# Low weights of the xbc stage: 768 of 1024 columns of every fourth unit on GpSimd, in place of 256 columns of each unit

## The chip, the core and the metric

The kernel runs on one core of one Trainium2 chip. The metric is the device time of one execution in microseconds. The engines are TensorE (PE, with its weight loads shown as PEld), VectorE (DVE), ScalarE (ACT), GpSimd (POOL) and SyncE (SP), whose queue issues nearly all transfers.

## The reference, cut to what matters

Two decoder layers on a sequence of 256 tokens of width 1024. Each is a half feed-forward, a token mixer, cross-attention on 256 memory tokens, and a second half feed-forward; a norm ends it. The mixer of layer 1 is a Mamba-2 block:

```python
z, xbc, dt = jnp.split(h @ w_in, [D_INNER, D_INNER + SSD_CONV_DIM], axis=-1)
xbc = jax.nn.silu(_causal_depthwise_conv(xbc, conv_kernel) + conv_bias)
xs, bm, cm = jnp.split(xbc, [D_INNER, D_INNER + SSD_GROUPS * D_STATE], axis=-1)
...   # per group g of 8: C B^T with decay, states, y = y_diag + y_off + x * d_skip
y = y.reshape(bsz, seq, D_INNER) * jax.nn.silu(z.astype(f32))
...   # group norm of y
return y.astype(h.dtype) @ w_out
```

The stage at issue computes `xbc = h @ w_in[:, 2048:6144]`, 4096 columns from 1024, together with all of the per-group work that follows it.

## The kernel before, in words

Every float32 product is made of three products of rounded parts: high weight by high input, high weight by low input, low weight by high input. Weights arrive in units of 128x1024 (one block of 128 output columns, eight blocks of 128 rows of the matrix) in four slots of `raw`. For each unit ACT writes the rounded copy `w_hi` (`split` of the scalar block, L412), and then the rest `w_lo = raw - w_hi` is made (`split` of the vector block, L836 by way of L851). A unit is used by 24 matmuls of PE (`unit`, L1449). AHEAD is 3: at step t the engines split unit t + 3.

The xbc stage has 32 units, four for each of eight groups (q = t mod 4 is 0 to 3): B, C and two of x. It is followed by eight steps of the output projection. Every engine runs its own list of steps in its own order, tied by semaphores; within an engine nothing overtakes. A table `due` says at which step each part of the group work falls. What one step of each engine holds:

- PE: the unit; at q = 0 the C B^T product and the transpose of a finished y (`yt`, L1804); at q = 1 the state and y products, then the transposes of x into bank 5 (`xt`, L1832); at q = 3 the product with the old state.
- ACT: `w_hi` of unit t + 3, the first tap of the convolution (L703), silu of the unit before; at q = 2 also `xn` and `xd`, the latter after DVE's `y_add`; squares at q = 1.
- DVE: at q = 1 first `a_rest` (the low part of the transposed y, read from bank 5, `a<-bank,cst,a`); at q = 3 first the scaling of y by its root (L1192); at q = 0 first `yoff`; then its part of `w_lo` (at q = 3 behind the convolution), three taps of the convolution (L839, `acc`), and at q = 1 and 2 the masks `m`, `y_add` and `xs`.
- POOL: its part of `w_lo` (L1416); at q = 0, from step 12 to step 28, the sum of y and `yoff` (L1422) and the product with the gate (L1425); at q = 2 a chain of 14 small operations for the inverse root (L1398 to L1404).

PE's transposes `xt` of step t wait for DVE's `a_rest` of the same step from step 17 on, since both use bank 5:

```python
pe.wait_ge(xbc_ready, 4 * g + 4)
at_least(pe, yt_ready, 2 * (g - 2))
```

`SHARED` (L311) names the units in which POOL makes columns `SHARED_W` to 1024 of `w_lo`, and DVE columns 0 to `SHARED_W`. PE's unit waits for both parts (L1474 to L1476), and so does SP's load of the unit four later into the same slot (L336 to L338). All other units are DVE's alone.

Of the kernel before, what the change touches and what calls it, by code (L numbers as in the profile page):

```python
# [34 lines left out]
GROUPS = 8  # L35
# [9 lines left out]
UNIT_W = KT * P  # L45
DOWN_W = FT // 2 * P
SLOTS = 4
AHEAD = 3
# [30 lines left out]
def plan():  # L79

    first, uses, n, used = {}, {}, 0, [0] * 4
    for name, units, _ in PHASES:
        first[name], uses[name] = n, list(used)
        n += units
        tiles = units // 2 if name[:4] == "down" or name[0] == "v" or name in ("z", "ssd_out") else units if units > 1 else 0
        banks = 2 if name[:4] == "down" else 4
        for b in range(banks):
            used[b] += tiles // banks
    return first, uses, n


def trunk(nc, x_t, mem_t, small, w_gu, w_down, w_conv_in, w_conv_out, w_z, w_xbc, w_dt, w_ssd_out,
          w_q, w_k, w_v, w_o, out_t, rows_d):
    first, uses, n_units = plan()
# [4 lines left out]
    with ExitStack() as ctx:  # L99
# [12 lines left out]
        def sem(name):  # L112
            return ctx.enter_context(nc.semaphore(name))
# [111 lines left out]
        lo_pool = sem("lo_pool")  # L225
# [11 lines left out]
        def at_least(eng, s, value):  # L237

            if isinstance(value, int) and value <= 0:
                return  # L240
            eng.wait_ge(s, value)
# [65 lines left out]

        LATE, LAST_ROOT = 5, 7
        MEM_AGAIN = 36
        SHARED_W = UNIT_W - 256  # L310
        SHARED = range(first["xbc"] + AHEAD, first["xbc"] + 4 * GROUPS)  # L311
        TAIL = {"y": {7: 35}, "zs": {7: 36}, "state": {7: 36}, "y_add": {7: 36}, "yo": {6: 34, 7: 36}, "yoff": {6: 35, 7: 37},
                "square": {6: 36, 7: 38}, "root": {6: 37, 7: 38}, "yn": {5: 35, 6: 37, 7: 38}, "yt": {5: 35, 6: 38, 7: 39}, "a_rest": {5: 36, 6: 39, 7: 40}}
        STEADY = {"cb": 4, "xt": 5, "b_nat": 5, "m0": 5, "m1": 6, "xn": 6, "y": 9, "zs": 9, "state": 10, "y_add": 10, "yo": 11,
# [17 lines left out]
        @block.sync  # L332
        def _(sp):
            def load(n, src, i=0):

                at_least(sp, lo_ready, n - SLOTS + 1 + SLOTS * i)  # L336
                if n - SLOTS in SHARED:
                    sp.wait_ge(lo_pool, n - SLOTS - SHARED[0] + 1)  # L338
                sp.dma_start(raw[:, n % SLOTS, 0:width[n]], src).then_inc(landed[n % SLOTS], 16)

            def load_x(k0, k1):
                sp.dma_start(x[:, k0:k1, :], x_t[:, k0:k1, :]).then_inc(x_in[k0], 16)

            def load_start(w):

                load_x(0, 1)
                load_x(1, 2)
                load_x(2, 4)
                sp.dma_start(raw[:, 1, 0:HALF_W], w[1][:, 0:HALF_W]).then_inc(half_in[1], 16)
                load_x(4, 6)  # L350
                load_x(6, 8)
                sp.dma_start(raw[:, 1, HALF_W:UNIT_W], w[1][:, HALF_W:UNIT_W]).then_inc(landed[1], 16)
                sp.wait_ge(x_in[2], 16)
                for n in range(2, SLOTS):
                    load(n, w[n])
                sp.dma_start(cst[:, C_EYE:C_CONVK], small[:, C_EYE:C_CONVK]).then_inc(eye_in, 16)
                for n in range(SLOTS, 3 * SLOTS):
                    load(n, w[n])
                    if n >= 2 * SLOTS:
                        k0 = 2 * (n - 2 * SLOTS)  # L360
                        sp.dma_start(mem[:, k0:k0 + 2, :], mem_t[:, k0:k0 + 2, :]).then_inc(mem_in, 16)
                sp.dma_start(cst[:, C_CONVK:C_ALL], small[:, C_CONVK:C_ALL]).then_inc(cst_in, 16)

            def load_z():

                for s in range(16):
                    load(first["z"] + s, w_z[s])
                    for g in SPREADS.get(s, ()):
                        if g == 0:
                            sp.wait_ge(rows_out, 16)  # L370
                        source = rows_d[:, HPG * g:HPG * g + HPG, :].rearrange("c h i -> c (h i)")
                        sp.dma_start(decay[:, g], source.unsqueeze(0).broadcast_to((P, 2, HPG * CHUNK))).then_inc(spread_in[g], 16)

            def load_phase(name, w, units):
                n0 = first[name]
                if name == "gu0":
                    load_start(w)
                else:
                    for s in range(SLOTS):
                        load(n0 + s, w[s])  # L380
                if units == 2 * SLOTS or name == "xbc":
                    for s in range(SLOTS, units):
                        load(n0 + s, w[s])
                else:
                    with sp.Fori(3 if name == "gu0" else 1, units // SLOTS) as i:
                        for s in range(SLOTS):
                            load(n0 + s, w[bass.ds(i * SLOTS + s, 1)].rearrange("a p n -> p (a n)"), i)

            sources = {"gu": w_gu, "down": w_down, "q": w_q, "k": w_k, "v": w_v, "o": w_o}
            whole = {"conv_in": w_conv_in, "conv_out": w_conv_out, "xbc": w_xbc, "ssd_out": w_ssd_out}  # L390
            for name, units, _ in PHASES:
                if name == "dt":
                    load(first["dt"], w_dt[0])
                elif name == "z":
                    load_z()
                elif name in whole:
                    load_phase(name, whole[name], units)
                else:
                    load_phase(name, sources[name[:-1]][int(name[-1])], units)
            for c, (c0, c1) in enumerate(OUT_CHUNKS):  # L400
                sp.wait_ge(out_ready, c + 1)
                sp.dma_start(out_t[:, 0, c0:c1], final[:, 0, c0:c1]).then_inc(out_landed, 16)
                if c < len(OUT_CHUNKS) - 1:
                    sp.wait_ge(out_ready_act, c + 1)
                    sp.dma_start(out_t[:, 1, c0:c1], final[:, 1, c0:c1]).then_inc(out_landed, 16)
            sp.wait_ge(out_landed, 16 * 2 * len(OUT_CHUNKS))
# [419 lines left out]
        def _(dve):  # L826
# [18 lines left out]
            def split(n, i=0):  # L845
                if n >= n_units:
                    return
                s = n % SLOTS
                w = SHARED_W if n in SHARED else width[n]
                dve.wait_ge(hi_ready, n + 1 + SLOTS * i)  # L850
# [490 lines left out]
        def _(pool):  # L1341
# [64 lines left out]
            def ssd():  # L1406
# [4 lines left out]
                for t in range(SSD_STEPS):  # L1411
                    if nx + t + AHEAD in SHARED:
                        n = nx + t + AHEAD
                        s = n % SLOTS
                        pool.wait_ge(hi_ready, n + 1)
                        nc.gpsimd.tensor_tensor(w_lo[s][:, SHARED_W:UNIT_W], raw[:, s, SHARED_W:UNIT_W],  # L1416
                                                w_hi[s][:, SHARED_W:UNIT_W].bitcast(F32), ALU.subtract).then_inc(lo_pool, 1)
                    if ("yoff", t) in due and due["yoff", t] < LATE:
# [28 lines left out]
        def _(pe):  # L1447
# [3 lines left out]
            def three(out, lh, ll, rh, rl, start, stop, check=False):  # L1451

                mm(out, lh, rh, start, False, check)
                mm(out, lh, rl, False, False, check)
                return mm(out, ll, rh, False, stop, check)
# [15 lines left out]
            def unit(n, out, blocks, k0, r, start, stop, i=0, ready=None, check=False, part=None):  # L1471

                s = n % SLOTS
                pe.wait_ge(lo_ready, n + 1 + SLOTS * i)  # L1474
                if n in SHARED:
                    pe.wait_ge(lo_pool, n - SHARED[0] + 1)  # L1476
                for k in part or range(blocks):
                    if ready:
                        pe.wait_ge(ready[0], ready[1] + k0 + k + 1)
                    w = slice(k * P, k * P + P)  # L1480
                    ins = three(out[:, 0:SEQ], w_hi[s][:, w], w_lo[s][:, w], r[:, 0, k0 + k, :], r[:, 1, k0 + k, :],
                                start and k == 0, stop and k == blocks - 1, check)
                if k == blocks - 1:
                    ins.then_inc(unit_done, 1)
# [103 lines left out]
            def ffn(f):  # L1588
# [26 lines left out]
                if f == 3:  # L1615
                    whole_tile(n0 + 2 * (KT - 2), free(name, KT - 2, 2))
                    out = free(name, KT - 1, 2)
                    for u in range(2):
                        unit(n0 + 2 * (KT - 1) + u, out, half, u * half, a, u == 0, u == 1)

            def project(name, b, tiles=KT):
                joined = name in ("conv_in", "q0", "q1")
                opening(pair_unit if joined else unit, name, b)
                for t in range(4, tiles):
                    one_unit = pair_unit if joined and t < 3 * KT - 1 else unit
                    one_unit(first[name] + t, free(name, t), KT, 0, h, True, True)
# [321 lines left out]
```

## Time and profile before

| | us |
|---|---|
| median of 3 runs (1278.91 to 1278.95) | 1278.94 |
| the profiled execution | 1279.39 |
| its span, first to last instruction | 1277.6 |
| PE busy in the span | 1268.6 |
| DVE busy | 991.6 |
| ACT busy | 766.2 |
| POOL busy | 263.1 |

A "busy" PE is one with a matmul in flight by the profile's model of its ends. The granted clock of TensorE has mean 0.998 of full speed. The xbc steps take from 808.8 to about 925 us of the span, and the output projection follows to about 971. Durations of instructions that stand behind each other on one engine overlap a little in the records, so that the distance between two starts is what one occupies. A number such as "[0.93 <-POOL ...]" at the end of a row of the timeline is the idle time of the engine before the row and who ended it.

### The profile page before, as it was taken

What the parts mean: (1) busy time and instruction counts of PE and PEld (TensorE: products, weight loads), DVE (VectorE), ACT (ScalarE), POOL (GpSimd) and SP (SyncE); (2) the same over time, 40 slices, a digit from 0 to 9 for tenths busy, and PEclk for the clock granted to TensorE, in tenths of its full rate; (3) what the DMA queues carried; (4) which work ended last, traced back from release to release, by engine and by line L of the source; (5) the groups of instructions that cost most, each with busy time, mean ns of one, the idle gap of its engine ahead of it and who ended that gap; (6) DMA issues with size and microseconds to landing.
All of it is one profiled execution on the core that took longest, in us unless ns stands there. A gap on an engine that the chain in (4) does not pass through costs nothing.

```text
span 1277.6 us, 23174 instructions
## 1 busy us (share of the span) xinstructions
PE 1268.6 (99%) x7882; PEld 1144.5 (90%) x7882; DVE 991.6 (78%) x1573; ACT 766.2 (60%) x1402; POOL 263.1 (21%) x339
## 2 busy tenths in 40 slices
PE   9999999999999999999999999999999999999997
PEld 7888888898899888888888888999999889888887
DVE  6877778897768787768778768989978777787754
ACT  6655654555655556545556456878866656556643
POOL 2433110123002111111111112336621201111111
PEclk9999999999999999999999999999999999999999
DMA  8555645655535556654556647644445554555661
GB/s 274 181 196 194 226 156 169 196 186 175 164 133 182 184 184 210 218 173 151 196 184 213 209 154 257 238 150 144 134 156 175 183 169 142 168 183 193 220 212 46
DMA packets 63093, 232.49 MB, mean 182 GB/s; under 512 B 7024, under 2 KB 8112, under 8 KB 62896
## 3 DMA queue, kind: packets, MB, share of 16 engines
q1 hardware_dynamic: 62224, 229.69, 54.5%
q10 hardware_dynamic: 800, 1.91, 0.4%
q8 instruction: 40, 0.66, 0.2%
q14 instruction: 29, 0.24, 0.1%
HBM read 230.49 MB, written 1.08 MB: 181 GB/s over the span
## 4 chain that ended last, share of the span: by engine, by line
PE 99%; DMA 0%; DVE 0%; issue 0%; ACT 0%; ACTq 0%; DVEq 0%
PE bank L1449 97%; DMA raw<-w_gu 0%; PE bank L1804 0%; PE bank L1832 0%; PE bank L1641 0%; PE bank L1579 0%; PE bank L1859 0%; DVE final L1337 0%; PE bank L1790 0%; ACT w_hi L412 0%; DVE h L839 0%; ACTq L777 0%; DVE w_lo L836 0%; ACTq L776 0%; DVEq L99 0%
## 5 line engine op out<-in xcount | busy, mean ns | idle before, releaser
L836 DVE TENSOR_TENSOR w_lo<-raw,w_hi 128x1024 fp32r<-128x1024 f32 (+3 forms) x403 | 519.6, 1292 | 29.0 <-ACT w_hi L412 28.7
L412 ACT ACTIVATE w_hi<-raw 128x1024 fp32r<-128x1024 f32 (+2 forms) x403 | 442.5, 1099 | 90.3 <-PE bank L1449 83.5
L1449 PE MATMUL bank<-h,w_hi 128*128 128x512 f32 x1744 | 425.7, 391 | 1.0 <-DVE h L839 0.9
L1449 PE MATMUL bank<-a,w_hi 128*128 128x256 f32 (+1 forms) x1878 | 381.5, 324 | 0.2 <-issue 0.2
L1449 PEld LDWEIGHTS bank<-h,w_hi 128*128 128x128 f32 x1744 | 317.7, 188 | 61.3 <-DVE h L839 1.5
L1449 PEld LDWEIGHTS bank<-a,w_hi 128*128 128x128 f32 x1878 | 312.6, 190 | 25.9 <-issue 0.6
L1449 PE MATMUL bank<-a,w_lo 128*128 128x256 f32 x1280 | 256.4, 283 | 0.0
L1449 PEld LDWEIGHTS bank<-h,w_lo 128*128 128x128 f32 x1736 | 228.5, 191 | 11.2
L1449 PE MATMUL bank<-h,w_lo 128*128 128x256 f32 x1736 | 233.7, 282 | 0.0
L412 ACT ACTIVATE corr<-bank 128x256 f32<-128x256 f32 x263 | 99.1, 377 | 207.8 <-PE bank L1449 207.7
L1449 PEld LDWEIGHTS bank<-a,w_lo 128*128 128x128 f32 x1280 | 201.0, 191 | 2.7
L1364 POOL TENSOR_TENSOR a<-t,a 128x256 f32 (+1 forms) x112 | 102.0, 911 | 492.0 <-ACT a L412 492.0
L836 DVE TENSOR_TENSOR t<-bank,corr 128x256 f32<-128x256 f32 x207 | 86.6, 419 | 88.0 <-ACT corr L412 81.4
L1352 POOL TENSOR_TENSOR ssq<-ssq,sq 128x256 f32<-128x256 f32 x51 | 51.2, 1004 | 181.3 <-ACT sq L445 180.5
L836 DVE TENSOR_TENSOR t<-t,rms 128x256 f32<-128x256 f32 x88 | 72.7, 827 | 3.1
L412 ACT ACTIVATE a<-t 128x256 f32 (+1 forms) x116 | 47.6, 412 | 37.0 <-DVE t L836 37.0
L412 ACT ACTIVATE h<-x,cst 128x256 fp32r<-128x256 f32 x64 | 32.3, 509 | 60.9 <-DVE x L836 60.3
L836 DVE TENSOR_TENSOR acc<-bank,corr 128x256 f32<-128x256 f32 x32 | 13.6, 424 | 67.6 <-ACT corr L412 67.6
L839 DVE SCALAR_TENSOR_TENSOR h<-x,cst,h 128x256 fp32r<-128x256 f32 x64 | 51.3, 806 | 8.7 <-ACT h L412 8.7
L1352 POOL TENSOR_TENSOR ssq<-sq 128x256 f32<-128x256 f32 x9 | 10.4, 1158 | 212.7 <-ACT sq L445 212.7
L839 DVE SCALAR_TENSOR_TENSOR acc<-bank,cst,acc 128x253 f32<-128x253 f32 (+2 forms) x96 | 46.0, 480 | 7.1 <-ACT acc L703 4.4
L836 DVE TENSOR_TENSOR t<-t,gate 128x256 f32<-128x256 f32 (+1 forms) x89 | 38.4, 431 | 10.9 <-ACT gate L465 1.9
(201 smaller groups left out, 1041.0 us busy)
## 6 DMA issues: line engine op xcount, KB each, us to landing
raw<-w_gu SPq DMA_DIRECT2D x174, 512.0 KB, 3.5
raw<-w_down SPq DMA_DIRECT2D x64, 704.0 KB, 4.2
raw<-w_xbc SPq DMA_DIRECT2D x32, 512.0 KB, 4.1
raw<-w_conv_in SPq DMA_DIRECT2D x24, 512.0 KB, 3.6
raw<-w_q SPq DMA_DIRECT2D x16, 512.0 KB, 3.5
raw<-w_k SPq DMA_DIRECT2D x16, 512.0 KB, 3.4
raw<-w_v SPq DMA_DIRECT2D x16, 512.0 KB, 3.5
raw<-w_o SPq DMA_DIRECT2D x16, 512.0 KB, 4.0
```

The source lines that it names most:

```text
L412: return nc.scalar.activation(out, in_, ACT.Copy, scale=scale)
L836: return nc.vector.tensor_tensor(out, a, b, op)
L839: return nc.vector.scalar_tensor_tensor(out=out, in0=a, scalar=scalar, in1=b, op0=op0, op1=op1)
L1352: nc.gpsimd.tensor_tensor(ssq[:, :], first_term[:, :], sq[k % 3][:, :], ALU.add).then_inc(ssq_step, 1)
L1364: nc.gpsimd.tensor_tensor(j(a_lo), src, j(a_hi).bitcast(F32), ALU.subtract).then_inc(a_ready, 1)
L1449: return nc.tensor.matmul(out, lhs, rhs, start=start, stop=stop, skip_group_check=check)
```

## The change

`SHARED` is now every fourth unit, from the fifth on (units 4, 8, ..., 28 of the stage, seven of them), and `SHARED_W` is 256: in these units POOL makes 768 columns and DVE 256. In the 22 other units that were shared (3, 5, 6, 7, 9, ..., 31) DVE makes all 1024. Unit t + 3 is split at step t, so the shared units fall on steps 1, 5, ..., 25, all with q = 1. The two counting waits follow the new list.

```diff
-        SHARED_W = UNIT_W - 256
-        SHARED = range(first["xbc"] + AHEAD, first["xbc"] + 4 * GROUPS)
+        SHARED_W = 256
+        SHARED = range(first["xbc"] + 4, first["xbc"] + 4 * GROUPS, 4)
...
                 if n - SLOTS in SHARED:
-                    sp.wait_ge(lo_pool, n - SLOTS - SHARED[0] + 1)
+                    sp.wait_ge(lo_pool, SHARED.index(n - SLOTS) + 1)
...
                 if n in SHARED:
-                    pe.wait_ge(lo_pool, n - SHARED[0] + 1)
+                    pe.wait_ge(lo_pool, SHARED.index(n) + 1)
```

## Rows read from the trace of the kernel before

**Rows 1.** The page: busy time of the engines, and the chain that ended last.
```profile
PE 1268.6 (99%) x7882; PEld 1144.5 (90%) x7882; DVE 991.6 (78%) x1573; ACT 766.2 (60%) x1402; POOL 263.1 (21%) x339
...
PE 99%; DMA 0%; DVE 0%; issue 0%; ACT 0%; ACTq 0%; DVEq 0%
```

**Rows 2.** Groups by shape, 795 to 935 us: busy us, mean ns of one, idle before.
```profile
L836 DVE TENSOR_TENSOR w_lo<-raw,w_hi 128x768 fp32r<-128x768 f32 x29 | 32.4, 1122 | 1.7 <-ACT w_hi L412 1.7
...
L1416 POOL TENSOR_TENSOR w_lo<-raw,w_hi 128x256 fp32r<-128x256 f32 x29 | 26.4, 913 | 45.7 <-ACT w_hi L412 45.5
```

**Rows 3.** Timeline of PE (start us, us): y products and xt transposes, steps 17 to 25.
```profile
872.09 0.63 PE L1832 MATMUL bank<-cst,raw 128*128 128x128 f32 x4
...
885.90 1.89 PE L1449 MATMUL bank<-xn,m 128*128 128x64 f32 x16
887.63 0.61 PE L1832 MATMUL bank<-cst,raw 128*128 128x128 f32 x4
...
903.16 0.61 PE L1832 MATMUL bank<-cst,raw 128*128 128x128 f32 x4
```

**Rows 4.** Timeline of DVE, from the convolution of step 19 to that of step 23.
```profile
881.18 1.51 DVE L839 SCALAR_TENSOR_TENSOR acc<-bank,cst,acc 128x253 f32<-128x253 f32 x3
882.61 1.42 DVE L836 TENSOR_TENSOR w_lo<-raw,w_hi 128x768 fp32r<-128x768 f32 x1
883.95 0.41 DVE L836 TENSOR_TENSOR t<-bank,e_acum 128x256 f32<-128x256 f32 x1
884.28 0.94 DVE L836 TENSOR_TENSOR w_lo<-raw,w_hi 128x768 fp32r<-128x768 f32 x1
885.15 1.50 DVE L839 SCALAR_TENSOR_TENSOR acc<-bank,cst,acc 128x253 f32<-128x253 f32 x3
886.57 0.86 DVE L839 SCALAR_TENSOR_TENSOR a<-bank,cst,a 128x256 fp32r<-128x256 f32 x2
887.35 1.32 DVE L836 TENSOR_TENSOR w_lo<-raw,w_hi 128x768 fp32r<-128x768 f32 x1
888.60 1.50 DVE L839 SCALAR_TENSOR_TENSOR acc<-bank,cst,acc 128x253 f32<-128x253 f32 x3
...
891.07 0.95 DVE L836 TENSOR_TENSOR w_lo<-raw,w_hi 128x768 fp32r<-128x768 f32 x1
893.37 0.68 DVE L836 TENSOR_TENSOR y<-bank,xd 128x512 f32<-128x512 f32 x1
...
895.91 0.62 DVE L1192 TENSOR_SCALAR t<-t,rms_y 128x256 f32<-128x256 f32 x2 [0.93 <-POOL rms_y L1404]
896.67 1.52 DVE L839 SCALAR_TENSOR_TENSOR acc<-bank,cst,acc 128x253 f32<-128x253 f32 x3
```

**Rows 5.** Timeline of POOL in the same stretch.
```profile
882.47 0.74 POOL L1416 TENSOR_TENSOR w_lo<-raw,w_hi 128x256 fp32r<-128x256 f32 x1 [0.83 <-ACT w_hi L412]
884.44 1.38 POOL L1422 TENSOR_TENSOR t<-t 128x256 f32<-128x256 f32 x1 [1.23 <-DVE t L836]
885.90 1.27 POOL L1425 TENSOR_TENSOR t<-t,gate 128x512 f32<-128x512 f32 x1
887.13 0.73 POOL L1416 TENSOR_TENSOR w_lo<-raw,w_hi 128x256 fp32r<-128x256 f32 x1
```

**Rows 6.** Timeline of ACT in the same stretch: xd, and the first tap of step 23.
```profile
894.09 1.14 ACT L412 ACTIVATE xd<-bank,cst 128x128 f32<-128x128 f32 x4
896.05 0.58 ACT L703 ACTIVATE acc<-bank,cst 128x256 f32<-128x256 f32 x1
```

**Rows 7.** Timeline of DVE at other steps (11, 15, 17 and 29).
```profile
850.28 1.51 DVE L839 SCALAR_TENSOR_TENSOR acc<-bank,cst,acc 128x253 f32<-128x253 f32 x3 [1.68 <-ACT acc L703]
...
865.14 1.10 DVE L1192 TENSOR_SCALAR t<-t,rms_y 128x256 f32<-128x256 f32 x2 [1.20 <-POOL rms_y L1404]
...
871.08 0.87 DVE L839 SCALAR_TENSOR_TENSOR a<-bank,cst,a 128x256 fp32r<-128x256 f32 x2
...
918.35 1.22 DVE L836 TENSOR_TENSOR w_lo<-raw,w_hi 128x1024 fp32r<-128x1024 f32 x1
```

## The prediction, made before the change was run

> **What bounds the kernel now.** I read the page first, then the groups of the xbc stage by shape, then PE, DVE, POOL and ACT one by one in the timeline. The page says PE: it is busy for 1268.6 of 1277.6 us and makes up 99% of the chain that ended last [rows 1]. So nothing that DVE or POOL does shows in the time unless it makes PE wait, and PE has nothing to give back in this stage. The question is only how near the other engines are to making it wait.
>
> The sensitive place is PE's `xt` transposes at q = 1, which wait for DVE's `a_rest` of the same step. At step 21 `a_rest` ends at 886.57 + 0.86 = 887.43 and `xt` starts at 887.63, 0.20 later [rows 3, 4]. At step 17 the distance is 872.09 - (871.08 + 0.87) = 0.14 [rows 3, 7]. I take 0.14 as what the hand-over itself takes, so the real slack is 0.06 us at step 21 and about none at step 17. PE's turn of four units, from `xt` to `xt`, is 15.54 and 15.53 us [rows 3].
>
> The other engines have a turn of their own. It runs through DVE from the convolution of step 19 to `y_add`, then over ACT back to DVE [rows 4, 6]. In distances between starts: convolution 1.43, `w_lo` of q = 3 1.34, `yoff` 0.33, `w_lo` of q = 0 0.87, convolution 1.42, `a_rest` 0.78, `w_lo` of q = 1 1.25, convolution with `cb` and `m` 2.47, `w_lo` of q = 2 with the convolution 2.30; then `y_add` until ACT's `xd` 0.72, `xd` and `w_hi` 1.96, first tap until DVE's next convolution 0.62. The sum is 15.49 us, from 881.18 to 896.67. That turn holds no wait for PE, and it is 0.04 us shorter than PE's. DVE's idle 0.93 us behind POOL's root [rows 4] lies beside it, because the convolution of step 23 starts when ACT's tap is done (896.05 + 0.58), not when DVE is free. So a turn that grows by more than 0.04 us makes PE wait, in full once the small slack is used up.
>
> **What the rows say of DVE against POOL.** A clean `w_lo` of 768 columns occupies DVE for 0.87 us, one of 1024 lasts 1.22 against 0.95 [rows 4, 7], so 256 columns more are 0.27 and one of 1024 occupies 1.14, one of 256 0.33. Three of the `w_lo` in rows 4 and 7 are clean, two are not: 1.42 at 882.61 and 1.32 at 887.35, and both started within 0.22 us behind a POOL operation (882.47 and 887.13) [rows 4, 5]. The first one, less its clean 0.94, really began at 883.09, and POOL's ended at 883.21. The other way round, POOL's sum at 884.44 took 1.38 us beside DVE's `w_lo` of 884.28. Operations of DVE that read a bank (convolution, `a_rest`, `yoff`) show no such stretch. So one of the two engines stands until the other's instruction is over, from about 0.12 us before the end that the record gives.
>
> The Trainium skill, page "SBUF — State Buffer", section "Who interferes with whom", has it so: a DVE instruction with two SBUF inputs and a GpSimd instruction that reads SBUF exclude each other, the first to issue holds the shared pair for its whole instruction, and the other "fully blocks". The rows agree for instructions of 0.7 to 1.4 us; no row shows one of 768 columns on POOL.
>
> **The change part by part.**
>
> POOL's 768 columns, called D. 256 clean columns took 0.73 us, and the 512 of the gate product 1.27 [rows 5]. The line through both gives D = 1.81; three times 0.73 gives 2.19; three times the mean 0.913, which has waiting in it [rows 2], gives 2.74. Below, two columns cannot go faster than the 2.1 ns of that line. I take 1.85, close to the line, since both its rows are of this stage. The skill's "GPSIMD Engine Reference", section "Elementwise — side-by-side cycle accounting", has 4497 ns for 2048 columns; a share of 768 would be an estimated 1.69, and by it the sum would be 0.4 us smaller.
>
> Who comes first at q = 1. POOL's `w_lo` follows its gate product, and this follows the sum, which begins when DVE's `w_lo` of q = 0 lets it. DVE's own `w_lo` of q = 1 follows convolution and `a_rest` behind that same instruction. Both move by the same 0.27 us, so POOL keeps its lead of 887.35 - 887.13 = 0.22. DVE's 256 columns then start 1.85 - 0.22 - 0.12 = 1.51 us late and take 0.33: 1.84 in place of 1.25, +0.59.
>
> The three others of the turn: at q = 0 and q = 2 1024 clean in place of 768 clean, +0.27 each; at q = 3 1.14 clean in place of 1.34, because POOL has nothing there any more, -0.20. The turn becomes 15.49 + 0.59 + 0.54 - 0.20 = 16.42 us, 0.89 longer than PE's 15.53.
>
> How many turns. From q = 1 to q = 1 with a 768-column operation of POOL and an `xt` that waits: steps 17 to 21, 21 to 25 and 25 to 29, three. Earlier steps: DVE still stood idle for 1.68 us at step 11 [rows 7], there is no `a_rest` before step 17, and POOL has no gate product in front of its `w_lo` before step 12; I price them at 0 (at the worst 0.3). The turn that leads to step 17 loses 0.54 on two larger `w_lo` (q = 3 and q = 0, both clean before), but the scaling of y at 865.14, which took 1.10 where the one at 895.91 took 0.62, and the late root in front of it [rows 4, 7] come free. I estimate a slack of 0.2 at step 17, between 0 and 0.5. So PE waits 0.7, 0.9 and 0.9 us at steps 21, 25 and 29. Behind step 29 all units are DVE's alone, as before; what is left there is that DVE now runs on PE's heels, 0.1. The sum is 2.6 us, no part of which comes back, since all behind it is PE's.
>
> What costs nothing: PE's wait for `lo_pool` (unit 24 would be ready at about 887.4 + 1.85, and it runs behind the next three units, over 4 us later); SP's refill of that slot, which waits 1 us longer for its release and has more than a step of time; POOL's chain for the root, which starts sooner without a `w_lo` of q = 2 in front. POOL does 7 operations in place of 29, 13 us of work in place of 26.4 [rows 2], all of it off the chain.
>
> By its own execution: 1279.39 + 2.6 = 1282.0. The median of the runs lies 0.45 below that execution, so 1281.5.
>
> **Rivals.**
>
> No stall, from the order at the lock (the other side). If DVE's 256 columns reach the pair ahead of POOL, which takes a shift of only 0.22 us, they cost 0.33 in place of 1.25, the turn is 15.49 + 0.54 - 0.20 - 0.92 = 14.91, less than 15.53, and PE never waits: 1278.9. It decides at every step 17, 21 and 25 anew. For it: the lead is small. Against it: in the rows both engines hang on the same DVE instruction and so move together. If only one or two of the three go so: +0.9 to +1.7, 1279.8 to 1280.6. This rival also covers a change that does what it says without touching PE.
>
> A longer D. At 2.19 the waits are 1.04, 1.23 and 1.23, and PE's state product, which waits for `yoff`, adds some 0.3: 3.9 with the tail, 1282.8. At 2.74 it is three times 1.78, less 0.2, and more of the small waits: 5.5 to 6.7, up to 1285.6. For it: 256-column operations with their mean of 0.913. Against it: the clean rows and the 512-column row.
>
> A gain by more than measurement: there is no PE idle time in this stage that could be given back beyond 0.1 us. Only a stall that the records hide could do it; 2 in 100.
>
> **How the numbers follow.** Forecast of three stalls of 0.7 to 1.0 (1281.0 to 1282.1): 0.50. Longer D: 0.15. Order turned at some or all steps, or a cover that I do not see: 0.33. Gain: 0.02. What can be told from no change is about 0.2%, 2.56 us, and my forecast lies on that line: of its 0.50 I put 0.31 above it and 0.19 below. Slower by over 0.2%: 0.31 + 0.15 = 0.46; within: 0.19 + 0.33 = 0.52; faster: 0.02. The range for 8 in 10 is 1278.8 to 1283.4; the forecast's own is 1281.0 to 1282.1.
>
> **What would show it.** POOL: seven `w_lo` of 128x768 at about 1.8 to 1.9 us when clean. DVE: 128x256 `w_lo` at steps 17, 21 and 25 recorded with 1.8 to 2.0 us instead of 0.41; 1024-column ones at 1.22 without stretch. PE: gaps of 0.6 to 1.0 us right before the L1832 transposes of steps 21, 25 and 29, put down to DVE's `a`, and a turn of 16.4 us between them. ACT idle before `xd`, behind `y_add`. The idle time behind POOL's root gone. Wrong would be: no gap before L1832, DVE's 256 columns at 0.4 us beside a stretched POOL operation, or gaps elsewhere (before a unit's first matmul behind POOL).

## The result and the profile after

The changed kernel takes 1281.67 us in the median of 16 runs (1280.95 to 1283.89, and one of 3982.93 that no other run repeats; without it the median is 1281.62), the kernel before 1279.02 us beside it (16 runs, 1278.43 to 1281.61). The ratio is 1.002, 95% interval 1.0014 to 1.0027: slower by 1.8 to 3.5 us. The forecast was 1281.5. The two profiled executions differ by less, 1280.95 against 1279.39: the changed kernel's stage is 2.34 us longer, but in its trace the stage also began 0.78 us earlier (first matmul at 808.04 against 808.82), and up to there the two kernels do the same work.

The page says in its fourth part where to look. PE made up 99% of the chain that ended last [rows 1]; now DVE and ACT have a share of it:

```profile
PE 94%; DVE 4%; ACT 1%; issue 1%; DMA 0%; ACTq 0%; DVEq 0%
PE bank L1449 93%; DVE w_lo L836 1%; DVE acc L839 1%; DMA raw<-w_gu 0%; ACT w_hi L412 0%; PE bank L1641 0%; DVE a L839 0%; DVE t L836 0%; ACT xd L412 0%; PE bank L1832 0%; DVE m L836 0%; PE bank L1579 0%; PE bank L1804 0%; ACT acc L703 0%; ACT xn L412 0%
```

The view of waits, for PE alone (us in total, times, longest), has one line that the kernel before has not:

```profile
PE bank L1832 <- DVE a L839: 1.9, 3, 0.7
```

PE's timeline has these three waits at steps 21, 25 and 29 (start us, us; the idle time in brackets is counted from the modelled end of the matmul before, so the distance between starts is the better measure):

```profile
871.17 0.61 PE L1832 MATMUL bank<-cst,raw 128*128 128x128 f32 x4
...
884.97 1.89 PE L1449 MATMUL bank<-xn,m 128*128 128x64 f32 x16
887.37 0.63 PE L1832 MATMUL bank<-cst,raw 128*128 128x128 f32 x4 [0.51 <-DVE a L839]
...
903.75 0.63 PE L1832 MATMUL bank<-cst,raw 128*128 128x128 f32 x4 [0.67 <-DVE a L839]
...
920.13 0.63 PE L1832 MATMUL bank<-cst,raw 128*128 128x128 f32 x4 [0.69 <-DVE a L839]
```

From the y products to `xt` it was 887.63 - 885.90 = 1.73 us before [rows 3] and is 2.40 now, so PE stands for 0.67. Its turns are 16.20, 16.38 and 16.38 us against 15.53 [rows 3]: 0.67 + 0.85 + 0.85 = 2.37 us. Now DVE, from the convolution of step 19 to that of step 23, which answers to rows 4:

```profile
880.90 1.52 DVE L839 SCALAR_TENSOR_TENSOR acc<-bank,cst,acc 128x253 f32<-128x253 f32 x3 [1.15 <-ACT acc L703]
882.33 1.21 DVE L836 TENSOR_TENSOR w_lo<-raw,w_hi 128x1024 fp32r<-128x1024 f32 x1
883.46 0.42 DVE L836 TENSOR_TENSOR t<-bank,e_acum 128x256 f32<-128x256 f32 x1
883.80 1.21 DVE L836 TENSOR_TENSOR w_lo<-raw,w_hi 128x1024 fp32r<-128x1024 f32 x1
884.93 1.51 DVE L839 SCALAR_TENSOR_TENSOR acc<-bank,cst,acc 128x253 f32<-128x253 f32 x3
886.35 0.87 DVE L839 SCALAR_TENSOR_TENSOR a<-bank,cst,a 128x256 fp32r<-128x256 f32 x2
887.14 1.88 DVE L836 TENSOR_TENSOR w_lo<-raw,w_hi 128x256 fp32r<-128x256 f32 x1
888.94 1.50 DVE L839 SCALAR_TENSOR_TENSOR acc<-bank,cst,acc 128x253 f32<-128x253 f32 x3
...
891.42 1.22 DVE L836 TENSOR_TENSOR w_lo<-raw,w_hi 128x1024 fp32r<-128x1024 f32 x1
...
893.98 0.68 DVE L836 TENSOR_TENSOR y<-bank,xd 128x512 f32<-128x512 f32 x1
...
895.51 0.61 DVE L1192 TENSOR_SCALAR t<-t,rms_y 128x256 f32<-128x256 f32 x2
897.28 1.51 DVE L839 SCALAR_TENSOR_TENSOR acc<-bank,cst,acc 128x253 f32<-128x253 f32 x3 [1.16 <-ACT acc L703]
```

POOL in the same stretch, answering to rows 5, and ACT, answering to rows 6:

```profile
885.67 1.26 POOL L1425 TENSOR_TENSOR t<-t,gate 128x512 f32<-128x512 f32 x1
886.90 1.84 POOL L1416 TENSOR_TENSOR w_lo<-raw,w_hi 128x768 fp32r<-128x768 f32 x1
```

```profile
894.70 1.15 ACT L412 ACTIVATE xd<-bank,cst 128x128 f32<-128x128 f32 x4 [1.00 <-DVE y L836]
895.71 1.07 ACT L412 ACTIVATE w_hi<-raw 128x1024 fp32r<-128x1024 f32 x1
896.66 0.58 ACT L703 ACTIVATE acc<-bank,cst 128x256 f32<-128x256 f32 x1
```

The row to see is DVE's at 887.14: 256 columns in a record of 1.88 us. POOL's instruction began 0.24 us earlier and ended at 888.74, and the convolution behind DVE's starts at 888.94. DVE's part of the unit occupies 1.80 us instead of 1.25 with a third of the columns. The other `w_lo` of the turn are clean (not stretched by the other engine), 1.13 each. DVE's idle time is not gone but has moved: it no longer stands behind POOL's root (0.93 in rows 4), but for 1.16 us behind ACT's first tap, because ACT itself stood 1.00 us in front of `xd`, behind DVE's `y_add`. So the idle time is one more mark of the turn over both engines, not slack in it.

### The profile page after: what moved, and what is told of

It reads as the page before. It is cut to its first block, busy times and chain, and to the rows that moved or that the text cites. A ratio compares the mean times of both kernels' runs of the same rounds, so it can differ in the third digit from the quotient of the medians.

```text
span 1279.2 us, 23121 instructions
## 1 busy us (share of the span) xinstructions
PE 1268.2 (99%) x7882; PEld 1144.1 (89%) x7882; DVE 993.9 (78%) x1573; ACT 765.9 (60%) x1402; POOL 252.8 (20%) x317
## 4 chain that ended last, share of the span: by engine, by line
PE 94%; DVE 4%; ACT 1%; issue 1%; DMA 0%; ACTq 0%; DVEq 0%
PE bank L1449 93%; DVE w_lo L836 1%; DVE acc L839 1%; DMA raw<-w_gu 0%; ACT w_hi L412 0%; PE bank L1641 0%; DVE a L839 0%; DVE t L836 0%; ACT xd L412 0%; PE bank L1832 0%; DVE m L836 0%; PE bank L1579 0%; PE bank L1804 0%; ACT acc L703 0%; ACT xn L412 0%
```

## The experiments

The theory is that of the prediction: at q = 1 DVE stands behind POOL's whole instruction, the turn over DVE and ACT becomes 16.38 us against PE's 15.53, and PE pays the difference at `xt`. Rival 1: DVE's larger number of columns is the cost. Rival 2: PE's unit (or the refill) waits for POOL's part, because it comes late. All seven kernels ran in five rounds with the kernel before beside them, eleven executions each, and six of e7b. In the table the turn is the distance between the `xt` of steps 21 and 25, and the stage is PE's stretch from the first matmul of unit 0 to the y transposes of step 35 in the profiled run, less that of the kernel before (132.11 us). The stage is read from one trace each, but it leaves out what differs elsewhere in the program. The intervals of e1, e2, e3 and e5 contain 1: by their times they cannot be told from the kernel before, and what is read from them beyond that rests on the traces. The times of different sessions are compared by their ratios.

| kernel | turn | stage | median | before beside it | ratio, 95% interval |
|---|---|---|---|---|---|
| before | 15.53 | 0 | | | |
| changed | 16.38 | +2.34 | 1281.67 | 1279.02 | 1.002, 1.0014 to 1.0027 |
| e1 POOL makes none | 15.71 | +0.79 | 1279.59 | 1278.81 | 1.0007, 0.9998 to 1.0016 |
| e2 DVE's part first | 15.53 | +0.39 | 1279.37 | 1278.81 | 1.0003, 0.9994 to 1.0012 |
| e3 POOL's in three | 15.52 | -0.19 | 1278.91 | 1278.81 | 1.0001, 0.9992 to 1.001 |
| e4 only q = 1 changed | 16.03 | +1.35 | 1280.46 | 1278.81 | 1.0013, 1.0004 to 1.0022 |
| e5 only the rest | 15.81 | +0.58 | 1279.79 | 1278.94 | 1.0004, 0.9995 to 1.0013 |
| e6 512 and 512 | 16.09 | +1.47 | 1280.57 | 1278.94 | 1.0011, 1.0002 to 1.002 |
| e7b POOL's 768 twice | 16.38 | +4.41 | 1283.45 | 1279.06 | 1.0032, 1.002 to 1.0044 |

**e1, no columns on POOL.**

```diff
-        SHARED = range(first["xbc"] + 4, first["xbc"] + 4 * GROUPS, 4)
+        SHARED = ()
```

> POOL makes no columns of w_lo in the xbc stage; DVE makes all 1024 of every unit, 5376 columns more than in the changed kernel. Theory (the lock: DVE's 256 columns stand behind POOL's 768-column instruction, the turn over DVE and ACT becomes 16.38 us against PE's 15.53): DVE's w_lo of q = 1 is then a clean 1.13 us in place of the 1.80 us it occupies in the changed kernel, the turn is 16.38 - 0.67 = 15.71, PE waits only about 0.2 us before each of the xt transposes of steps 21, 25 and 29 (0.4 to 0.7 in all), and the time is 1279.5 to 1279.8, about 2 us less than the changed kernel's. Rival 1 (the larger share of DVE is what costs: columns, not the lock): DVE has 5376 columns more at 1.04 ns, so it is slower than the changed kernel, by up to 5.6 us, 1282 to 1287, and PE's waits grow.

The turn is 15.71 to the digit, and the time is about 2 us under that of the changed kernel (ratio 1.0007 against 1.002), with 5376 columns more on DVE. Rival 1 gave 1282 at least, which is a ratio of 1.0025, and the interval ends at 1.0016: as the cause of the whole it is out. It is not nothing, though. The turn is still 0.18 us over PE's, and here that is DVE's own columns alone: PE stands for 0.17, 0.17 and 0.16 us at steps 21, 25 and 29, and for 0.23 (871.56 - 869.60 - 1.73) at step 17, which I had not expected. What each part costs is divided in e4 and e5. In this kernel all of DVE's `w_lo` in the turn are clean, that of q = 1 too:

```profile
887.04 1.22 DVE L836 TENSOR_TENSOR w_lo<-raw,w_hi 128x1024 fp32r<-128x1024 f32 x1
888.18 1.51 DVE L839 SCALAR_TENSOR_TENSOR acc<-bank,cst,acc 128x253 f32<-128x253 f32 x3
```

DVE is through with 1024 columns of its own after 1.14 us, sooner than with 256 beside POOL's 768.

**e2, the same columns, the other order.**

```diff
                         pool.wait_ge(hi_ready, n + 1)
+                        pool.wait_ge(lo_ready, n + 1)
```

> The changed kernel, but POOL also waits for DVE's 256 columns of the same unit before it makes its 768: the same work, one wait more, the other order at the lock. Theory: DVE's part at q = 1 costs 0.33 us in place of 1.80, the turn is 16.38 - 1.47 = 14.91, below PE's 15.53, no wait of PE before xt, time as before the change, 1279.0 (1278.6 to 1279.4). Rival 1 (DVE's columns): same columns, so as the changed kernel, 1281.7. Rival 2 (PE's unit or SP's refill waits for POOL's part, which comes late): POOL's part is now later by about 0.7 us, so slower than the changed kernel, 1281.7 to 1284, with PE waiting before the first matmul of units 20, 24 and 28 of the stage.

A wait added on POOL takes PE's three waits away. POOL and DVE at step 21:

```profile
887.91 1.85 POOL L1417 TENSOR_TENSOR w_lo<-raw,w_hi 128x768 fp32r<-128x768 f32 x1 [0.73 <-DVE w_lo L836]
```

```profile
887.35 0.42 DVE L836 TENSOR_TENSOR w_lo<-raw,w_hi 128x256 fp32r<-128x256 f32 x1
887.68 1.51 DVE L839 SCALAR_TENSOR_TENSOR acc<-bank,cst,acc 128x253 f32<-128x253 f32 x3
```

POOL's part starts 0.73 us behind its gate product in place of right behind it, and the time falls: rival 2 is not what costs the changed kernel 2.4 us. But it is real at another place. PE waits once in this kernel, before unit 4, the first shared one:

```profile
820.58 0.47 PE L1450 MATMUL bank<-a,w_hi 128*128 128x256 f32 x2 [0.36 <-POOL w_lo L1417]
```

By the distance between starts PE stands for 0.52 us. Unit 4 is split at step 1, when the splits are not yet three units ahead of PE: DVE's part was made from 818.03 on, and PE wanted the unit at about 820.1. POOL's part has no 4 us to spare there. Counted from the first matmul of the stage it starts at 10.11 us (818.59 - 808.48) against 8.36 in the changed kernel (816.40 - 808.04), 1.75 later, so about 1.2 us were to spare. This wait is the +0.39 of the stage, which I had not expected here.

**e3, POOL's 768 columns by three instructions of 256.**

```diff
-                        nc.gpsimd.tensor_tensor(w_lo[s][:, SHARED_W:UNIT_W], raw[:, s, SHARED_W:UNIT_W],
-                                                w_hi[s][:, SHARED_W:UNIT_W].bitcast(F32), ALU.subtract).then_inc(lo_pool, 1)
+                        for c0 in range(SHARED_W, UNIT_W, 256):
+                            c = slice(c0, c0 + 256)
+                            ins = nc.gpsimd.tensor_tensor(w_lo[s][:, c], raw[:, s, c], w_hi[s][:, c].bitcast(F32), ALU.subtract)
+                        ins.then_inc(lo_pool, 1)
```

> The changed kernel, but POOL makes its 768 columns by three instructions of 256, back to back; the last one signals. Theory, if the pair is given up at the end of each instruction and DVE gets in between: DVE waits for the first only, 0.73 - 0.24 - 0.12 = 0.37, and needs 0.33: 0.70 in place of 1.80, the turn is 15.28, no wait of PE, 1279.0. If POOL's next instruction holds the pair again before DVE gets it (an open point, a rival on the mechanism): DVE's part takes as long as now or 0.3 us longer (three times 0.73 is 2.19), waits of 0.7 to 1.2 us, 1281.7 to 1282.8. Rival 1 (columns) and rival 2 (POOL's part late): as the changed kernel or slower, 1281.7 to 1282.5.

The first branch came out: DVE gets in between. Its 256 columns occupy 0.72 us (0.70 expected) and POOL's three last 2.31 us together:

```profile
886.49 2.31 POOL L1418 TENSOR_TENSOR w_lo<-raw,w_hi 128x256 fp32r<-128x256 f32 x3
```

```profile
886.71 0.80 DVE L836 TENSOR_TENSOR w_lo<-raw,w_hi 128x256 fp32r<-128x256 f32 x1
887.43 1.50 DVE L839 SCALAR_TENSOR_TENSOR acc<-bank,cst,acc 128x253 f32<-128x253 f32 x3
```

Same columns, same order, more instructions and more time on POOL, and no wait of PE. So it is the length of the one instruction in front of DVE that counts. This version is the best of those run, but it is level with the kernel before (1.0001); 0.19 us of its stage is too little to tell from one trace each.

**e4, the kernel before with 768 columns on POOL at q = 1 alone.** `SHARED` is that of before, with a width for each unit:

```diff
-        SHARED_W = UNIT_W - 256
+        SHARED_W = {n: 256 if (n - first["xbc"]) % 4 == 0 else 768 for n in SHARED}
```

> The kernel before with one part of the change alone: POOL makes 768 columns of every fourth unit (steps with q = 1), and still 256 of each other unit from unit 3 on, DVE the rest. DVE has 3584 columns fewer than before. Theory: the turn is that of before, 15.49, with 1.80 for 1.25 at q = 1: 16.04, so 0.51 us over PE's, three waits before xt of about 0.5 us, +1.3 to +1.6, 1280.3 to 1280.6, slower than before although DVE has less to do. Rival 1 (DVE's columns cost): fewer columns than before, so not slower than before, 1279.0 or less.

DVE has less to do than before, and the kernel is slower: the turn is 16.03 (16.04 expected), and PE stands for 0.26, 0.50 and 0.51 us before `xt` (the first was expected at 0.5 too). The row of step 21 is that of the changed kernel again:

```profile
887.38 1.87 DVE L836 TENSOR_TENSOR w_lo<-raw,w_hi 128x256 fp32r<-128x256 f32 x1
889.17 1.51 DVE L839 SCALAR_TENSOR_TENSOR acc<-bank,cst,acc 128x253 f32<-128x253 f32 x3
```

**e5, the other part alone**: POOL works at q = 1 only, with 256 columns.

```diff
-        SHARED_W = 256
+        SHARED_W = 768
```

> The other part of the change alone: POOL works on every fourth unit only (q = 1), but with 256 columns there as before; DVE makes 768 of these units and 1024 of all others. Theory: the turn is 16.38 with 1.25 in place of 1.80 at q = 1: 15.83, 0.30 us over PE's 15.53. Waits before xt of about 0.1 to 0.3, 0.3 and 0.3 us; stretch of PE from the first unit of the stage to the y transpose of step 35 longer than before by 0.7 to 0.9; time 1279.5 to 1279.8. Rival 1 (DVE's columns): 3584 columns more on DVE than in the changed kernel, so slower than it, 1281.7 or more.

The turn is 15.81 (15.83 expected). The two parts add up: they lengthen the turn of 15.49 us by 0.54 and 0.32, the whole change by 0.89. So DVE's standing behind POOL makes about 0.54 of it, and the columns that DVE has more at q = 0 and q = 2, less what it no longer waits for at q = 3, make 0.32: rival 1 is the smaller part of the cost. In the stage they make 1.35 + 0.58 = 1.93 us against 2.34, less than the whole, which fits that each of the two kernels has the small slack against PE (0.04 us in each turn, and what there is at step 17) for itself.

**e6, half and half**: `SHARED_W = 512`.

> The changed kernel with 512 columns of POOL and 512 of DVE in every fourth unit. Theory: POOL's instruction lasts 1.27, DVE waits 1.27 - 0.24 - 0.12 = 0.91 for it and needs 0.60: 1.51 in place of 1.80 at q = 1, the turn is 16.09, 0.56 over PE's: waits of about 0.4, 0.56 and 0.56 us, stage +1.5, time 1280.4 to 1280.7, between the kernel before and the changed one, though DVE has 1792 columns more than in the changed kernel. Rival 1: slower than the changed kernel.

POOL's instruction lasts 1.28 us and DVE's 512 columns are recorded with 1.60:

```profile
887.44 1.60 DVE L836 TENSOR_TENSOR w_lo<-raw,w_hi 128x512 fp32r<-128x512 f32 x1
888.96 1.50 DVE L839 SCALAR_TENSOR_TENSOR acc<-bank,cst,acc 128x253 f32<-128x253 f32 x3
```

1.52 us occupied (1.51 expected), turn 16.09. With 256, 512 and 768 columns on POOL at q = 1 (e5, e6, changed) the turn is 15.81, 16.09 and 16.38: each 256 columns moved from DVE to POOL here make it 0.28 us longer, 0.55 more of standing still less 0.27 of DVE's work.

**e7b, POOL's 768 columns twice**: the instruction, a wait for its end, the instruction again.

> The changed kernel, but POOL makes its 768 columns twice: the first instruction, a wait for its end, the same instruction again; the second one signals. Theory: DVE's 256 columns stand behind the first only and cost 1.80 us as now; the second moves POOL's end by about 2 to 2.2 us, which meets only the start of the mask m (0.1 to 0.2 us) and idle time in front of the root. Turn 16.4 to 16.6, waits of 0.7, 0.9 and 0.9 us before xt, time 1281.6 to 1282.4, as the changed kernel. Rival (POOL's whole time at q = 1 is what counts, by whatever wait): 1.84 us more in each turn, 1285 to 1287. Rival 2 (PE waits for POOL's part): waits before the first matmul of units 20, 24 and 28.

The turn is 16.38, as expected, and not 1.84 us longer: after the first instruction DVE gets in, and the second meets nothing in the turn. At step 21 it ends at 893.97 (890.14 + 3.83), and DVE's mask starts at 894.05. The time is 1 us above what I gave. Two waits that the turn does not see were missing: 0.66 us by the record (0.81 by the distance between starts) before unit 4 for POOL's part, as in e2, and one more wait at the `xt` of step 17, 874.24 - 871.72 - 1.73 = 0.79:

```profile
871.72 1.89 PE L1455 MATMUL bank<-xn,m 128*128 128x64 f32 x16
874.24 0.63 PE L1838 MATMUL bank<-cst,raw 128*128 128x128 f32 x4 [0.63 <-DVE a L839]
```

DVE is late at step 17 because POOL's second instruction does meet it three steps earlier, at step 14:

```profile
857.49 4.52 POOL L1417 TENSOR_TENSOR w_lo<-raw,w_hi 128x768 fp32r<-128x768 f32 x2
```

```profile
860.21 2.87 DVE L836 TENSOR_TENSOR w_lo<-raw,w_hi 128x1024 fp32r<-128x1024 f32 x1
...
867.25 0.61 DVE L1192 TENSOR_SCALAR t<-t,rms_y 128x256 f32<-128x256 f32 x2 [1.20 <-POOL rms_y L1404]
```

DVE gets to its `w_lo` of step 14 while POOL's second instruction runs (to 862.01), and its record is 2.87 us against 1.22 clean, 1.65 longer. POOL's chain for the root starts late by the same instruction, and DVE then stands for 1.20 us in front of the scaling at step 15. In the changed kernel POOL's one instruction was over at 857.43, ahead of DVE's `w_lo` of that step at 858.13, and the wait in front of the scaling was 0.37. This is read from the trace; no run takes it apart.

## Why the prediction was right, step by step

- The place and the mechanism: `xt` behind `a_rest`, at steps 21, 25 and 29, no other wait of PE in the stage. As forecast.
- POOL's 768 columns: 1.84 us by the row shown, 1.83 to 1.85 in the clean ones, where 1.85 was taken from 256 and 512 columns. The longer durations of the rival did not come at steps 17, 21 and 25. At steps 5, 9 and 13 the records are 2.21, 2.46 and 2.02 us, where no `xt` waits for `a_rest`, and they made no wait of PE.
- The order: POOL led by 0.24 us at step 21 (0.22 expected) and by 0.22 and 0.24 at the two others; no turn went the other way. That both engines hang on DVE's `w_lo` of q = 0 was argued only from the code and the rows; e2 shows what the other order is worth.
- DVE at q = 1: 1.80 us against 1.84. The others: 1.13 each, so +0.26, +0.26 and -0.21 against +0.27, +0.27 and -0.20. Turn 16.38 against 16.42.
- Slack at step 17: `a_rest` ended at 870.82 and `xt` began at 871.17, 0.35; less the 0.14 of the hand-over 0.21. The 0.2 was an estimate between 0 and 0.5, so that it came this near is in part luck. First wait 0.67 (0.7), the others 0.85 (0.9).
- The tail: from the `xt` of step 29 to the y transposes of step 35 22.36 us against 22.25, +0.11 (0.1).
- Sum: 2.37 + 0.11 = 2.48 in the waits against 2.6, +2.34 in the stage as a whole, +2.65 in the medians. The waits come behind step 17; the stretch from unit 0 to there is 0.14 us shorter than before (63.13 against 63.27), which makes 2.48 into 2.34. The waits explain the median within its interval; the remaining 0.2 to 0.3 us is below what the runs can tell.
- Not quite right: that POOL's part may come later at no cost. It holds from unit 8 on; at unit 4 only about 1.2 us are to spare. In e2 POOL's part came 1.75 us later and PE stood for 0.52; in e7b it ended 2.05 us later and PE stood for 0.81. In the changed kernel itself it cost nothing.
- The view that gave the number was not the busy share. DVE's rose by only 2.3 us in the whole span (991.6 to 993.9) and POOL's fell by 10.3 (263.1 to 252.8), while the turn grew by 0.89.

The Trainium skill, page "SBUF — State Buffer", names in the section "Who interferes with whom" a VectorE instruction with two SBUF inputs and a GpSimd instruction that reads SBUF as contending for one port pair, an exclusive lock. That whichever starts first holds it for the whole instruction stands for this pair of instructions in the page's section "SBUF: two separate sides". The runs bear it out up to instructions of 1.84 us, and e3 shows the instruction, not a run of them, as its unit.

The Trainium skill, page "GPSIMD Engine Reference", section "Elementwise — side-by-side cycle accounting", has 4497 ns for 2048 columns, from which an estimated 1.69 us follows for 768; the row has 1.84. By that estimate the sum would have been 0.5 us smaller (three times 0.16), not 0.4 as the prediction says.

## What to carry to other kernels

Where two engines exclude each other by instruction, do not ask how many columns each has but how long the one instruction is that the other meets, and at which place in its queue: cut it, or let the engine on the critical turn go first. Look for the closed turn over the engines beside the bound one (here DVE and ACT, 15.49 us against PE's 15.53) and add up distances between starts along it; with so little slack nearly all that is put into the turn is paid (0.85 of 0.89 us in the second and third turn here), while work beside it was free.

## What I had not expected of the hardware

- DVE gets the pair between two POOL instructions that follow each other without a wait: POOL's three of 256 columns took 2.31 us with DVE's 256 columns among them.
- The hand-over from DVE's `a_rest` to PE's transposes took 0.14 to 0.15 us each time that PE waited (887.37 - 886.35 - 0.87 = 0.15).
